# A token tile loaded and rounded in three parts at the start of a hybrid decoder block

## What was changed

The first half of X[0] is loaded as two quarters of 256 columns, both from ScalarE's queue, each with a semaphore of its own. VectorE rounds the first quarter (`tensor_scalar`, by the gain, into `h_hi`); ScalarE rounds the second quarter and the second half. VectorE's low parts of X[0] follow in three parts, and its differences for `lb` come behind them. ScalarE's exponential and the table for the square root come behind the weights of k = 1. The products of k = 0 run in the order of `opening_products`: 18 of 256 columns and 9 of 512, in place of 18 of 512. The warm-up has 18 products.

```diff
--- before.py
+++ after.py
@@ -13,6 +13,8 @@
 GROUP = 4
 KT = 8
 FIRST = 3
+QUARTER = 256
+FIRST_PARTS = ((0, QUARTER), (QUARTER, HALF), (HALF, 2 * HALF))
 RING = 3
 RAW = 3
 
@@ -199,7 +201,7 @@
 
         ident_loaded, masks_loaded, rcount_loaded = sem("ident_loaded"), sem("masks_loaded"), sem("rcount_loaded")
         x_loaded = [sem(f"x_loaded{k}") for k in range(KT)]
-        x_half_loaded = sem("x_half_loaded")
+        x_part_loaded = [sem(f"x_part_loaded{i}") for i in range(2)]
         first_loaded = [sem(f"first_loaded{k}") for k in range(KT)]
         w_loaded = [sem(f"w_loaded{i}") for i in range(RAW)]
         gain_loaded = sem("gain_loaded")
@@ -209,6 +211,7 @@
         const_ready, ones_ready, warm_done = sem("const_ready"), sem("ones_ready"), sem("warm_done")
         lb_step, lb_exp = sem("lb_step"), sem("lb_exp")
         xhi_ready, xlo_ready, sq_ready, acc_ready = sem("xhi_ready"), sem("xlo_ready"), sem("sq_ready"), sem("acc_ready")
+        xhi_first = sem("xhi_first")
         fhi_ready, flo_ready, a_done = sem("fhi_ready"), sem("flo_ready"), sem("a_done")
         ss_done, rms_ready, rin_ready, rinb_done, rinb_ready = sem("ss_done"), sem("rms_ready"), sem("rin_ready"), sem("rinb_done"), sem("rinb_ready")
         hi_ready, lo_ready, unit_done = sem("hi_ready"), sem("lo_ready"), sem("unit_done")
@@ -253,9 +256,17 @@
             return FS[h % 3]
 
 
-        def prepared(k):
+        def first_part(part):
+
+            return slice(*FIRST_PARTS[part])
+
+        def high_done(k):
 
             return k + 2
+
+        def low_done(k):
+
+            return k + 3
 
         TOT = {1: F_own[:]}
         at = 0
@@ -321,13 +332,15 @@
         @block.scalar
         def _(act):
             def high_x(k, part=None):
-                cols = slice(0, T) if part is None else slice(part * HALF, (part + 1) * HALF)
-                act.wait_ge(x_half_loaded if part == 0 else x_loaded[k], 16)
+                cols = slice(0, T) if part is None else first_part(part)
+                act.wait_ge(x_part_loaded[1] if part == 1 else x_loaded[k], 16)
                 act.activation(h_hi[:, k, cols], X[k][:, cols], ACT.Copy, scale=g1[:, k:k + 1]).then_inc(xhi_ready, 1)
 
             def square_x(k):
                 if k >= 3:
                     act.wait_ge(acc_ready, k - 2)
+                if k == 0:
+                    act.wait_ge(x_part_loaded[0], 16)
                 act.activation(FS[0][:] if k == 0 else FS[1 + (k - 1) % 2][:], X[k], ACT.Square).then_inc(sq_ready, 1)
 
             def first_high(k):
@@ -346,19 +359,21 @@
                     act.wait_ge(a_done, (3, 6, 8)[unit[2] - 1])
                 act.activation(split_target(unit, w_hi, v_hi), raw(n), ACT.Copy).then_inc(hi_ready, 1)
 
-            act.dma_start(X[0][:, 0:HALF], x_t[0][:, 0:HALF]).then_inc(x_half_loaded, 16)
+            for part in range(2):
+                act.dma_start(X[0][:, first_part(part)], x_t[0][:, first_part(part)]).then_inc(x_part_loaded[part], 16)
             act.wait_ge(const_ready, 3)
             act.activation(frms[:, 0:1], zero[:, 0:1], ACT.Exp).then_inc(warm_done, 1)
             first_high(0)
-            high_x(0, 0)
             high_x(0, 1)
-            act.wait_ge(lb_step, 3)
-            act.activation(lbl, lbl, ACT.Exp).then_inc(lb_exp, 1)
-            act.wait_ge(warm_done, 1)
-            act.activation(frms[:, 0:1], eps[:, 0:1], ACT.Sqrt).then_inc(warm_done, 1)
+            high_x(0, 2)
             for k in range(1, KT):
                 high_x(k)
                 first_high(k)
+                if k == 1:
+                    act.wait_ge(lb_step, 3)
+                    act.activation(lbl, lbl, ACT.Exp).then_inc(lb_exp, 1)
+                    act.wait_ge(warm_done, 1)
+                    act.activation(frms[:, 0:1], eps[:, 0:1], ACT.Sqrt).then_inc(warm_done, 1)
                 square_x(k - 1)
                 if k == 6:
                     split(EARLY[0])
@@ -499,8 +514,11 @@
         @block.vector
         def _(dve):
             def low_x(k, part=None):
-                cols = slice(0, T) if part is None else slice(part * HALF, (part + 1) * HALF)
-                dve.wait_ge(xhi_ready, part + 1 if part is not None else prepared(k))
+                cols = slice(0, T) if part is None else first_part(part)
+                if part == 0:
+                    dve.wait_ge(xhi_first, 1)
+                else:
+                    dve.wait_ge(xhi_ready, part if part else high_done(k))
                 dve.scalar_tensor_tensor(out=h_lo[:, k, cols], in0=X[k][:, cols], scalar=g1[:, k:k + 1], in1=h_hi[:, k, cols].bitcast(f32),
                                          op0=ALU.mult, op1=ALU.subtract).then_inc(xlo_ready, 1)
 
@@ -523,13 +541,15 @@
 
             dve.memset(ones, 1.0).then_inc(ones_ready, 1)
             dve.wait_ge(first_loaded[0], 16)
+            dve.wait_ge(x_part_loaded[0], 16)
+            dve.tensor_scalar(h_hi[:, 0, first_part(0)], X[0][:, first_part(0)], g1[:, 0:1], None, ALU.mult).then_inc(xhi_first, 1)
+            for part in range(3):
+                low_x(0, part)
+            first_low(0)
             dve.tensor_tensor(lbm[:], lbl[:, 0, :], lbl[:, 1, :], ALU.max).then_inc(lb_step, 1)
             dve.wait_ge(lb_step, 1)
             for r in range(2):
                 dve.tensor_tensor(lbl[:, r, :], lbl[:, r, :], lbm[:], ALU.subtract).then_inc(lb_step, 1)
-            low_x(0, 0)
-            low_x(0, 1)
-            first_low(0)
             for k in range(1, KT):
                 low_x(k)
                 first_low(k)
@@ -776,21 +796,39 @@
 
         @block.tensor
         def _(pe):
+            def opening_products():
+
+                pe.wait_ge(fhi_ready, 1)
+                for part, i in ((0, 0), (0, 1), (1, 0), (1, 1), (2, 0), (2, 1), (0, 2), (1, 2), (2, 2)):
+                    cols = first_part(part)
+                    w, h = ((v_hi, h_hi), (v_hi, h_lo), (v_lo, h_hi))[i]
+                    if i == 0:
+                        pe.wait_ge(*((xhi_ready, part) if part else (xhi_first, 1)))
+                    elif i == 1:
+                        pe.wait_ge(xlo_ready, part + 1)
+                    elif part == 0:
+                        pe.wait_ge(flo_ready, 1)
+                    for head in range(FIRST):
+                        mm = pe.matmul(F_BANK[head][:, cols], w[:, head * P:(head + 1) * P], h[:, 0, cols],
+                                       start=(i == 0 and part != 1), stop=False, skip_group_check=True)
+                return mm
+
             def first_products(k, products):
 
                 for i in products:
                     w, h = ((v_hi, h_hi), (v_hi, h_lo), (v_lo, h_hi))[i]
                     if i == 0:
                         pe.wait_ge(fhi_ready, k + 1)
-                    elif i == 2:
+                        pe.wait_ge(xhi_ready, high_done(k))
+                    elif i == 1:
+                        pe.wait_ge(xlo_ready, low_done(k))
+                    else:
                         pe.wait_ge(flo_ready, k + 1)
                     for half in range(2):
                         cols = slice(half * HALF, (half + 1) * HALF)
-                        if i < 2 and (half == 0 or k == 0):
-                            pe.wait_ge(xlo_ready if i else xhi_ready, prepared(k) if k else half + 1)
                         for head in range(FIRST):
                             mm = pe.matmul(F_BANK[head][:, cols], w[:, k * FCOLS + head * P:k * FCOLS + (head + 1) * P], h[:, k, cols],
-                                           start=(k == 0 and i == 0), stop=(k == KT - 1 and i == 2), skip_group_check=True)
+                                           start=False, stop=(k == KT - 1 and i == 2), skip_group_check=True)
                 return mm
 
             def keep_warm(count):
@@ -799,8 +837,9 @@
                     pe.matmul(BZ[:, 0:P], ones, ones, start=True, stop=True)
 
             pe.wait_ge(ones_ready, 1)
-            keep_warm(17)
-            for k in range(KT - 1):
+            keep_warm(18)
+            opening_products().then_inc(a_done, 1)
+            for k in range(1, KT - 1):
                 first_products(k, (0, 1, 2)).then_inc(a_done, 1)
             pe.wait_ge(acc_ready, KT - 1)
             pe.wait_ge(const_ready, 3)
```

## What the kernel has to compute

```python
h = rmsnorm(x, norm_g)
proj = jnp.einsum('btd,de->bte', h, w_in)          # pool_in, pool_gate, q, f_logit, i_in, rec_gate
y_pool = causal_multiscale_pool(pool_in, pool_w, pool_scale) * jax.nn.silu(pool_gate)
f = lb + (1.0 - lb) * jax.nn.sigmoid(f_logit)
rec = hgrn2_chunked(heads(jax.nn.silu(q)), heads(1.0 - f), heads(i_in), heads(jnp.log(f)))
rec = rec * lax.rsqrt(jnp.mean(rec * rec, axis=-1, keepdims=True) + EPS)
y_rec = rec.reshape(B, T, D_REC) * rec_norm_g * jax.nn.silu(rec_gate)
x = x + jnp.einsum('bte,ed->btd', jnp.concatenate([y_pool, y_rec], axis=-1), w_out)
return rmsnorm(x, final_norm_g)
```

## Where the time went without the edit

| core | warm-up ends | first product starts | span | span less start |
|---|---|---|---|---|
| 0 | 7.15 | 6.92 | 301.9 | 295.0 |
| 1 | 6.50 | 8.00 | 303.1 | 295.1 |
| 2 | 6.99 | 8.12 | 303.4 | 295.3 |
| 3 | 7.91 | 7.67 | 302.8 | 295.1 |
| 4 | 7.83 | 7.67 | 303.4 | 295.7 |
| 5 | 7.68 | 7.44 | 302.5 | 295.1 |
| 6 | 7.32 | 7.08 | 302.2 | 295.1 |
| 7 | 6.46 | 8.00 | 303.0 | 295.0 |

### Its profile

One profiled execution on the slowest core, in us unless ns is written; L12 is line 12 of the kernel. 1 busy time (PEld: TensorE's weight loads), 2 busy tenths in 40 slices (PEclk: granted clock), 3 DMA queues, 4 the chain that ended last, 5 costly groups with the idle time before them and its releaser, 6 DMA issues. The chain is left out here.

```text
span 303.4 us, 3900 instructions; the slowest of 8 cores (301.9 to 303.4 us)
## 1 busy us (share of the span) xinstructions
PE 296.3 (98%) x1554; PEld 252.6 (83%) x1554; DVE 198.8 (66%) x230; ACT 133.2 (44%) x159; POOL 1.3 (0%) x8
## 2 busy tenths in 40 slices
PE   8999999999999999999999999999999999999992
PEld 8888888888888888988888888878888888888871
DVE  0799839969996448476445767795566856523673
ACT  3998256221525525625645322433142450505553
POOL 0000000000000000001000000000000000000000
PEclk9999999999999999999999999999999999999997
DMA  6993580232045264375474322552551509352131
GB/s 167 312 329 103 207 235 10 95 114 70 0 145 183 90 207 137 90 249 157 134 220 136 130 70 72 159 185 52 158 163 48 182 25 247 130 178 71 64 144 69
DMA packets 12833, 42.00 MB, mean 138 GB/s; under 512 B 1552, under 2 KB 2832, under 8 KB 12816
## 3 DMA queue, kind: packets, MB, share of 16 engines
q1 hardware_dynamic: 12528, 41.24, 43.7%
q10 hardware_dynamic: 288, 0.52, 0.7%
HBM read 41.23 MB, written 0.52 MB: 138 GB/s over the span
## 5 line engine op out<-in xcount | busy, mean ns | idle before, releaser
L521 DVE TENSOR_TENSOR w_lo<-w_raw,w_hi 128x1024 fp32r<-128x1024 f32 x55 | 66.9, 1223 | 52.6 <-ACT w_hi L347 51.3
L347 ACT ACTIVATE w_hi<-w_raw 128x1024 fp32r<-128x1024 f32 x55 | 58.2, 1059 | 48.6 <-DMA w_raw<-w_units 14.7
L858 PE MATMUL BW<-v_hi,h_hi 128*128 128x512 f32 x128 | 51.9, 406 | 0.0
L858 PE MATMUL BW<-v_lo,h_hi 128*128 128x512 f32 x128 | 50.0, 391 | 0.0
L858 PE MATMUL BW<-v_hi,h_lo 128*128 128x512 f32 x128 | 49.9, 390 | 0.0
L400 ACT ACTIVATE v_pre<-BW,rin 128x512 f32<-128x512 f32 x14 | 9.7, 690 | 56.1 <-PE BW L858 56.0
L858 PEld LDWEIGHTS BW<-v_lo,h_hi 128*128 128x128 f32 x128 | 24.0, 188 | 5.3
L858 PEld LDWEIGHTS BW<-v_hi,h_lo 128*128 128x128 f32 x128 | 24.1, 188 | 4.3
L858 PEld LDWEIGHTS BW<-v_hi,h_hi 128*128 128x128 f32 x128 | 24.1, 188 | 4.2
L381 ACT ACTIVATE FS<-FS 128x1024 f32<-128x1024 f32 x8 | 8.5, 1060 | 20.3 <-DVE FS L570 20.2
L580 DVE TENSOR_TENSOR_SCAN FS<-FS,zero 128x896 f32<-128x896 f32 x8 | 16.2, 2020 | 0.3
(11 more groups left out here) (191 smaller groups left out, 529.2 us busy)
## 6 DMA issues: line engine op xcount, KB each, us to landing
w_raw<-w_units SPq DMA_DIRECT2D x63, 512.0 KB, 4.4
rinB<-gains SPq DMA_DIRECT2D x3, 512.0 KB, 6.7
w_raw<-w_first SPq DMA_DIRECT2D x7, 192.0 KB, 9.8
kT<-x_t SPq DMA_DIRECT2D x2, 512.0 KB, 8.0
v_own<-x_t SPq DMA_DIRECT2D x1, 512.0 KB, 9.7
S<-x_t SPq DMA_DIRECT2D x1, 512.0 KB, 9.9
Q<-x_t SPq DMA_DIRECT2D x1, 512.0 KB, 11.0
tok<-x_t SPq DMA_DIRECT2D x1, 512.0 KB, 11.9
```

Of the source, the lines that this page charges most:

```text
L347: act.activation(split_target(unit, w_hi, v_hi), raw(n), ACT.Copy).then_inc(hi_ready, 1)
L521: dve.tensor_tensor(split_target(unit, w_lo, v_lo), raw(n), split_target(unit, w_hi, v_hi).bitcast(f32), ALU.subtract).then_inc(lo_ready, 1)
L858: mm = pe.matmul(BW[:, t % 2 * HALF:(t % 2 + 1) * HALF], x[:, k, tile], w[:, cols], start=(k == 0 and i == 0), stop=(k == KT - 1 and i == ...
```

## A guess before measuring

The kernel was taken as bound by when TensorE gets its first real product on the latest core. That start goes from 8.12 to 7.8, less 0.32, plus 0.13 for smaller products: about 0.2 us faster, 305.2 us, range 304.8 to 305.75.

## On the chip

Run time stayed within half a per cent, up by 0.25%.

The changed kernel takes 306.05 us (median of 32 runs, 305.41 to 306.54) against 305.18 us for the kernel before (31 runs, 304.80 to 306.32): a ratio of 1.0025, 95% interval 1.0019 to 1.0031. By the means, 306.02 against 305.26, it is 0.76 us slower.

What follows compares the result with a forecast made beforehand.

Steps and rivals of the forecast that it cites:

- the strongest case on the other side: Slowest core's start set by the warm-up in every run: it gains nothing, pays 0.14 and 0.13 us, giving 305.7 us.
- The step that failed first: After TensorE's first real product it hardly waits, so only the latest core's start counts; the rest takes 295.0 to 295.7 us.
- span less start: A core's span without the time before TensorE's first real product, put at 295.0 to 295.7 us on all eight cores.
- The gain on the late cores: Opening, cores whose start waits for data: VectorE's rounding of a quarter removes 0.66 us; core 2 would start near 7.5.
- the wrong kind: Two kinds of core: first product set by data (2, 1, 7) or by the warm-up (4, 0, 3, 5, 6).
- The sum for the slowest core: Latest start from 8.12 to 7.8, less 0.32, plus 0.13 for the smaller products: about 0.2 us faster.
- The warm-up product: One more product in the warm-up delays cores whose start it sets by 0.14 us; cores 3 and 4 start at 7.8.
- 18 products of 256 columns: Products of k = 0: at 0.12 us each against 0.225 for 512 columns, about 0.13 us more than the 9 replaced.
- The exponential and the table load: On ScalarE: both move to where it has slack; no time was added for them.

## Looking back

### Why the prediction was wrong

The prediction was 305.2 us, 0.2 us faster, in a range of 304.8 to 305.75, and 305.7 us as the strongest case on the other side. The kernel takes 306.05 us and became 0.76 us slower (ratio 1.0025, interval 1.0019 to 1.0031), from two causes: one halt of VectorE that the change moved to a place where TensorE waits for it, and an opening that gained nothing at the second token tile and cost more at the first. With three idle instructions (memsets of one column that nothing reads) added to VectorE's program, and nothing else, the kernel before became 0.36 us slower by the means (ratio 1.0014, 1.0005 to 1.0023). With that cost taken out of the changed kernel by one more idle instruction, it was still 0.33 us slower (1.0011, 1.0002 to 1.0021), and what is left of the change there is its opening.

**The step that failed first** was that the opening alone counts, since "from there on TensorE hardly waits, and span less start is 295.0 to 295.7 us". That number is no constant of the kernel. VectorE halts once for about 0.37 us more than its usual gap at a fixed place of its instruction stream, and the change puts three instructions ahead of it. The halt then falls between two products that TensorE's transposes near 203 us depend on, and VectorE's gap goes from 0.09 to 0.46 us, TensorE's wait from 0.29 to 0.66. Before, it passed unseen behind the second of them. With four instructions more it falls in front of a long semaphore wait and is hidden, and the 0.37 us come back. The halt's place and cost are shown by moving it in two kernels. What it is stays an inference.
```profile
q14 instruction: 1, 0.01, 1.9%
```

The Trainium skill says in "Runtime: NRT & Kernel Launch", section "Instruction fetch mechanics", that an engine's instructions come in 16 KiB blocks and that crossing a boundary is mostly hidden. If the halt is such a crossing, the traces agree where another instruction still runs or a wait follows, and differ in the changed kernel, where it costs 0.37 us. The load behind the halt is 8 KB; twelve others of the same trace are 16 KB, on another queue, and which engine each serves is not shown.

**The gain on the late cores was real and was given back.** The prediction took 0.66 us off the way from the weights to the first product. It measured 0.50 to 0.60: from 1.28 and 1.37 us to 0.78, on cores where the weights are late. But the prediction never asked when the second quarter would land, and so put this wait at nothing. The last data of the first 512 columns landed 0.25 to 0.57 us behind the weights on seven cores before (1.02 on the eighth), and 1.12 to 1.52 behind them after the change. The second load is issued 0.44 us behind the first and its data follow on the same queue. The smaller rows are a small part of it: a row of 1 KB costs a DMA engine 46 ns, so 92 for what a row of 2 KB moves in 84, which is an estimated 0.06 us over the 8 rows of an engine. So ScalarE idles 0.64 us and TensorE waits between the products of the quarters, and k = 0 takes 4.73 us on the slowest core, where it took 4.17 to 4.21 on every core before. The first product of k = 1 starts 5.50 and 5.48 us behind the weights on cores 1 and 4, and 5.56 and 5.48 on cores 1 and 2 of the kernel before: the gain at k = 1 is next to nothing. With one load for both quarters, k = 0 took 4.30 to 4.41 us on all cores, with quarters and all.

**Two cores were put with the wrong kind.** The prediction had core 4 start behind the warm-up, and core 7 like core 2, behind its weights. These lines of the kernel before, core 4 first and then core 7, say otherwise:

```profile
6.39 0.52 ACT L335 ACTIVATE v_hi<-F_own 128x384 fp32r<-128x384 f32 x1 [3.72 <-DMA F_own<-w_first]
```

```profile
6.18 0.52 ACT L335 ACTIVATE v_hi<-F_own 128x384 fp32r<-128x384 f32 x1 [3.51 <-DMA F_own<-w_first]
7.13 1.38 ACT L326 ACTIVATE h_hi<-kT,F_own 128x512 fp32r<-128x512 f32 x2 [0.42 <-DMA kT<-x_t]
```

Core 4's first product, at 7.67, is 1.28 us behind the weights, as on core 2, and 0.12 behind the start of the last warm-up product, where cores 3, 5 and 6 have 0.03. So its data came last, if only just. On core 7 ScalarE idles 0.42 us for the tokens, which land last. The sum for the slowest core doesn't change by this.

**The warm-up product was mis-sized.** It was put at 0.14 us, from counts of matmuls in a window of half a microsecond; such a count takes in those that only reach into the window at its edges, 7 where about 4.5 start. In the changed kernel, the timeline of core 0 from 5.2 us has

```profile
5.04 1.73 PE L837 MATMUL BZ<-region 128*128 128x128 f32 x14
6.52 0.36 PE L812 MATMUL BX<-h_hi,v_hi 128*128 128x256 f32 x1
```

that is 14 half products, the last of which starts at 6.49: 0.112 us apart. A product is two of them, and its start-to-start time is 0.223 us at the end of every warm-up. On the cores whose start the warm-up sets, the bill is then 0.22 and 0.12 us for the quarters, 0.34 together, and these cores had nothing to gain. With the halt hidden, taking the 18th product away alone gave 0.10 us by the means and nothing by the ratios; only its length in the trace is shown.

**What held:** 18 products of 256 columns cost 0.13 us more than 9 of 512 by the prediction, and 0.12 by the trace, 4.31 us for k = 0 against 4.19 where nothing is waited for. Rounding helped a little here: 0.47 us for four products is 0.1175 each, which gives 0.09. The exponential and the table load did move into slack: from k = 1 until 203 us TensorE's products keep their times to within 0.04 us.

With the halt hidden, the two quarters in one load and 17 warm-up products, the changed kernel came to 1.0003 (0.9992 to 1.0013) of the kernel before. So the three together are shown, and of them the halt by itself. What stays open is how the 0.33 us of the opening divide between the warm-up product and the late quarter. Each alone moved the time by 0.08 to 0.10 us by the means and by 0.03 or nothing by the ratios, less than the runs resolve.

One thing the prediction did not look at moves single times by more than these. Single cores take up to 1.4 us longer than others from k = 1 to the end, in the kernel before as well (291.6 on core 4). They lose it near 296 us, where the last weights come late. This is the slowest core, 0, of the kernel with all three taken away:

```profile
295.98 1.06 ACT L361 ACTIVATE w_hi<-w_raw 128x1024 fp32r<-128x1024 f32 x1 [2.36 <-DMA w_raw<-w_units]
297.09 0.73 PE L966 MATMUL BX<-w_hi,h_hi 128*128 128x512 f32 x2 [0.73 <-ACT w_hi L361]
```

On most cores ScalarE idles 1.0 to 1.5 us there, and TensorE doesn't wait. An excess of more than 0.3 us stands on 1 of 16 cores in the two traces with the old opening and on 10 of 48 in the six with the new one. That is too few to say whether the new opening makes it more frequent, so a part of its 0.33 us may lie there. Why the load is late stays open.

### What to carry to other kernels

A change at the head of a program shifts every instruction behind it: compare the two traces product by product to the end, and if an "issue" gap shows up far from the edit, add an idle instruction on that engine and see whether it moves. When a load is cut so that work can start early, ask when the last piece lands and not only the first, for the pieces behind the first must arrive as fast as the new order uses them up. Price an instruction by the distance of its starts in a long stretch, not by counts in a short window.

### What the runs showed of the hardware that was not expected

- VectorE halts, for 0.37 us above its normal gap (0.46 against 0.09), at the same place of its instruction stream on all eight cores. Three instructions added ahead of that place move the halt from behind a product to in front of it, and a fourth moves it ahead of the semaphore wait before that.
- During the warm-up the granted clock reads 1.00 from the first product on, while products start every 0.427 us at first and every 0.223 later, nearly a factor of two, as between the levels of 1.2 and 2.4 GHz. The moment of the step differs from core to core, and the end of 17 equal products lies between 6.46 and 7.91 us. The Trainium skill's "TensorE: Matmul & The Clock Gate", in "Part 1: The HAM clock gate (the "warmup" mystery)", says that the number of cold matmuls varies from run to run, and the traces agree: on core 4 of the changed kernel 12 products keep the slow distance in one execution and 8 in another.
